# Hybrid GDN, MLA and MoE layer on one core: other PSUM banks for row transposes, an instruction order of its own for each engine in the mixing stage, and other places for small loads

### Which function is being tuned?

```python
h = rms_norm(x, norm_mix_w[l])
proj = h @ w_in[l]
q_a, k_a, v_a, z_a, a_a, b_a, c_q, c_kv, k_r = jnp.split(proj, split_pts, axis=-1)
o_a = gated_deltanet(q_a, k_a, v_a, z_a, a_a, b_a, conv_w[l], a_log[l], dt_bias[l], gdn_norm_w[l])
o_b = mla(c_q, c_kv, k_r, positions, q_norm_w[l], w_uq[l], kv_norm_w[l], w_ukv[l], mla_out_norm_w[l])
x = x + jnp.concatenate([o_a, o_b], axis=-1) @ w_out[l]
x = x + moe_ffn(rms_norm(x, norm_ffn_w[l]), router_w[l], router_b[l], w1[l], b1[l], w2[l], b2[l])
...
return rms_norm(x, norm_final_w)

# the expert of a block of tokens, in moe_ffn
hp = xb @ w1[e] + b1[e]
x_glu = jnp.minimum(hp[:, ::2], SWIGLU_LIMIT)
x_lin = jnp.clip(hp[:, 1::2], -SWIGLU_LIMIT, SWIGLU_LIMIT)
act = x_glu * jax.nn.sigmoid(SWIGLU_ALPHA * x_glu) * (x_lin + 1)
return act @ w2[e] + b2[e]
```

### What does the change do?

- Expert stage. In narrow items the rows of the next item are transposed into `pV[0]` and `pT[1]`, the overflow rows into `pV[1]`, and both halves of the activations into `pT[0]`; wide items keep their banks. TensorE's waits, and the order of the splits on ScalarE and VectorE, follow from that. In front of the loop the row splits come before the second weight unit's, and the loads of units 2 and 3 are issued after the first gather has landed.
- Mixing stage. `ORDER` becomes one list for each engine, with the turning steps cut into four and the overlaps into two, and some of TensorE's waits are placed later or put on another producer. TensorE starts when `w_uq` has landed; `w_ukv` and two constant loads are waited for at the key step.
- Output projection. Two small loads go to ScalarE's queue, and the first tile's copies and the first split of `w_out` are issued earlier.
- Final norm. The gain is loaded from ScalarE's queue instead of behind the 8 row loads, and the mean of tile i+1 is issued before the scaling of tile i.

```diff
@@ -799,7 +799,8 @@
 LEVELS = range(1, 6)
-_DELTA = (["rates", "scaled", "turn_k", "turn_q", "overlap", "x0"]
+_DELTA = (["rates", "scaled", "keys_turned", "scaled_keys_turned", "queries_turned", "scaled_queries_turned",
+           "overlap", "query_overlap", "x0"]
           + [f"{s}{n}" for n in LEVELS for s in ("y", "z")]
...
@@ -811,7 +812,11 @@
-_AHEAD = [4, 6, 7, 7, 9, 10, 13, 16, 17, 20, 21, 22, 24, 26, 27, 28, 29, 31, 31, 32, 32, 33, 33]
+_AHEAD = {
+    "tensor": [1, 1, 1, 2, 2, 2, 4, 5, 5, 8, 10, 13, 15, 16, 19, 20, 22, 24, 25, 26, 28, 28, 30, 31, 31, 33],
+    "vector": [0, 0, 0, 2, 4, 4, 4, 7, 7, 9, 9, 15, 17, 17, 20, 23, 23, 23, 25, 26, 29, 29, 29, 31, 31, 33],
+    "scalar": [0, 2, 2, 2, 2, 2, 2, 5, 5, 7, 12, 12, 15, 17, 20, 21, 21, 23, 26, 27, 28, 28, 28, 30, 30, 33],
+}
...
@@ -822,7 +827,7 @@
-ORDER = _merge(_DELTA, _ATTEND, _AHEAD)
+ORDER = {engine: _merge(_DELTA, _ATTEND, ahead) for engine, ahead in _AHEAD.items()}
...
@@ -893,6 +898,8 @@
+
+        LATER_WEIGHTS = 16 * (KKV + 2)
         weights_in, zeroed, pool_turn = sem("weights_in"), sem("mix_zeroed"), m.turn
...
@@ -957,7 +965,7 @@
             pe.wait_ge(zeroed, 3)
-            pe.wait_ge(weights_in, 16 * (KQ + KKV + 2))
+            pe.wait_ge(weights_in, 16 * KQ)
...
@@ -972,28 +980,33 @@
                     g = m.g[:, ds(t, 1), :].rearrange("p a h -> p (a h)")
-                    g_dve.wait(pe, "o", t, back=1)
                     g_act.wait(pe, "o1", t, back=1)
-                    g_dve.wait(pe, "S1", t, back=1)
                     for n, which in enumerate(("cum", "same", "first", "second")):
...
                     g_pe.mark(last, "rates")
+                    g_dve.wait(pe, "S1", t, back=1)
                     g_dve.wait(pe, "g_cum", t)
                     g_pe.mark(pe.matmul(gB[:], m.c("ones"), g_cum[:], start=True, stop=True), "decay")
-                if step == "turn_k":
+                if step == "keys_turned":
+                    g_dve.wait(pe, "o", t, back=1)
                     pe.wait_ge(in_loaded["k"], 16 * t + 16)
                     turn_heads(gC, k_in, "kT")
+                if step == "scaled_keys_turned":
                     g_dve.wait(pe, "kb", t)
                     turn_heads(gA, kb, "kbT")
-                if step == "turn_q":
+                if step == "queries_turned":
                     pe.wait_ge(in_loaded["q"], 16 * t + 16)
+                    g_dve.wait(pe, "diff", t)
+                    turn_heads(gB, q_in, "qT")
+                if step == "scaled_queries_turned":
                     g_dve.wait(pe, "qd", t)
-                    turn_heads(gB, q_in, "qT")
                     g_act.wait(pe, "kT", t)
...
                 if step == "overlap":
+                    g_act.wait(pe, "kT", t)
                     g_dve.wait(pe, "kbT", t)
                     per_head(gA, kT, kbT, "AT")
+                if step == "query_overlap":
                     g_act.wait(pe, "qT", t)
...
@@ -1002,13 +1015,12 @@
                     g_pool.wait(pe, f"LT{n}", t)
-                    g_act.wait(pe, "X", t) if n == 1 else g_dve.wait(pe, f"XT{n - 1}", t)
+                    g_act.wait(pe, "X", t) if n == 1 else g_dve.wait(pe, f"X{n - 1}", t)
                     per_head(gA, LT[n], X, f"Y{n}")
...
                     g_act.wait(pe, f"Y{n}", t)
-                    if n == 1:
-                        g_dve.wait(pe, "QKT", t)
+                    g_dve.wait(pe, "QKT" if n == 1 else f"XT{n - 1}", t)
                     if n < 5:
...
@@ -1021,11 +1033,10 @@
                         g_dve.wait(pe, "wT", t)
-                        g_act.wait(pe, "u", t)
                     else:
                         g_dve.wait(pe, "S0", t)
-                        g_act.wait(pe, "o0", t)
                     per_head(gC, wT, S, f"wS{j}")
+                    g_act.wait(pe, "o0" if j else "u", t)
                     per_head(gA, qdT, S, f"qS{j}")
...
@@ -1045,6 +1056,7 @@
                 if step == "keys":
+                    pe.wait_ge(in_loaded["z"], LATER_WEIGHTS)
                     a_dve.wait(pe, "out", t, back=1)
...
@@ -1255,7 +1268,7 @@
             for k in range(KKV):
-                act.dma_start(w_ukv[:, k, :], A["w_ukv"][k * P:(k + 1) * P, :]).then_inc(weights_in, 16)
+                act.dma_start(w_ukv[:, k, :], A["w_ukv"][k * P:(k + 1) * P, :]).then_inc(in_loaded["z"], 16)
...
@@ -1646,6 +1657,8 @@
         def _(act):
+            act.dma_start(gdn_w[:], A["gdn_norm"]).then_inc(mix_small, 16)
+            act.dma_start(mla_w[:], A["mla_norm"]).then_inc(mix_small, 16)
             for stages in (copy_act, mix_act, x_act, gate_act):
...
@@ -1696,15 +1709,19 @@
-            for i in range(5):
+            for i in range(2):
                 square_attn(i)
+            act.copy(gdn_s[0][:], m.gdn_o[:, 0, :])
+            square_attn(2)
             act.wait_ge(attn_n, 1)
-            copy_mixed(0, 0)
-            for i in range(5, NT):
-                square_attn(i)
+            copy_act.mark(act.copy(attn_s[0][:], m.attn_o[:, 0, :]), "copied")
+            square_attn(3)
+            split_weights(0, range(1))
             act.wait_ge(mix_small, 32)
             take_mixed(0, 0)
-            split_weights(0)
+            split_weights(0, range(1, 4))
+            for i in range(4, NT):
+                square_attn(i)
             split_bias()
...
@@ -1746,10 +1763,11 @@
             norm_attn(0)
-            mean_attn(1)
+            split_weights(0, range(1))
             dve.wait_ge(mix_small, 32)
             take_mixed(0, 0)
-            split_weights(0)
+            split_weights(0, range(1, 4))
+            mean_attn(1)
             dve.wait_ge(r_small, SMALL)
...
@@ -2005,6 +2023,12 @@
+        def turned(wide):
+            if wide:
+                return {"A": pT[0], "B": pT[1], "x0": pT[0], "x1": pT[1], "over": pT[0]}
+            return {"A": pT[0], "B": pT[0], "x0": pV[0], "x1": pT[1], "over": pV[1]}
+
...
@@ -2081,11 +2105,12 @@
             load_b1(e, 0)
-            for u in range(1, 4):
+            load_unit(e, 1)
+            sp.wait_ge(added[0], 16)
+            sp.sem_inc(sp_turn, 1)
+            for u in range(2, 4):
                 load_unit(e, u)
             pairs, rest = number_of_pairs(sp), number_of_rest_items(sp)
-            sp.wait_ge(added[0], 16)
-            sp.sem_inc(sp_turn, 1)
             load_next(1, False)
...
@@ -2222,27 +2247,28 @@
                 for k in range(4):
-                    last = pe.transpose(pT[bank][:, P * k:P * k + P], rows[:, 512 * half + P * k:512 * half + P * k + P], ident)
+                    last = pe.transpose(bank[:, P * k:P * k + P], rows[:, 512 * half + P * k:512 * half + P * k + P], ident)
                 x_pe.mark(last, f"x{half}")
...
                 for k in range(KD):
-                    last = pe.transpose(pT[bank][:, OVER * k:OVER * k + OVER], over_rows[:, P * k:P * k + P], ident[0:OVER, 0:OVER])
+                    last = pe.transpose(bank[:, OVER * k:OVER * k + OVER], over_rows[:, P * k:P * k + P], ident[0:OVER, 0:OVER])
                 ox_pe.mark(last, "over")
...
             pe.wait_ge(added[0], 16)
-            turn_x(0, 0)
-            turn_x(1, 1)
+            to = turned(True)
+            turn_x(0, to["x0"])
+            turn_x(1, to["x1"])
             pe.wait_ge(added[1], 16)
...
             pe.sem_inc(pe_turn, 1)
-            turn_over_x(0)
+            turn_over_x(to["over"])
             pe.wait_ge(made_ready, 16)
...
             def item(n, i, wide, then_wide, slot):
-                rest = not wide and not then_wide
+                rest, to = not wide and not then_wide, turned(wide)
                 if rest:
...
@@ -2258,10 +2284,8 @@
                             o_dve.wait(pe, "lo_B", i)
-                        if rest:
-                            ox_dve.wait(pe, "over", pairs)
                         e_dve.wait(pe, "act_A", n)
-                        turn_act(n, "A", 0)
+                        turn_act(n, "A", to["A"])
                     main_pe.mark(hidden(2 * c + 1, n, slot), f"h{c}")
...
@@ -2277,23 +2301,28 @@
                 pe.wait_ge(gathered[0], 16 * n + 16)
-                e_dve.wait(pe, "lo_A", n)
-                turn_x(0, 0)
+                if wide:
+                    e_dve.wait(pe, "lo_A", n)
+                if then_wide:
+                    o_dve.wait(pe, "y1", i)
+                turn_x(0, to["x0"])
                 if wide:
...
                     e_dve.wait(pe, "lo_B", n, back=1)
-                turn_x(1, 1)
+                turn_x(1, to["x1"])
+                if not wide:
+                    e_dve.wait(pe, "lo_A", n)
                 e_act.wait(pe, "y", n, back=1)
...
                     pe.wait_ge(gathered[1], 16 * i + 16)
-                    x_dve.wait(pe, "x0", n + 1)
                     pe.sem_inc(pe_turn, 1)
-                    turn_over_x(0)
-                x_dve.wait(pe, "x1", n + 1)
+                    turn_over_x(to["over"])
+                if wide:
```

(92 more changed lines are left out.)

2 lines of the change are left out of this document (removed).

### What did one profiled run look like?

One profiled execution on the slowest core, in us unless ns is written; L12 is line 12 of the kernel. 1 busy time (PEld: TensorE's weight loads), 2 busy tenths in 40 slices (PEclk: granted clock), 3 DMA queues, 4 the chain that ended last, 5 costly groups with the idle time before them and its releaser, 6 DMA issues. The chain is left out here.

```text
span 2728.6 us, 40386 instructions
## 1 busy us (share of the span) xinstructions
PE 2516.7 (92%) x13022; PEld 2067.6 (76%) x13022; DVE 1883.3 (69%) x2412; ACT 1350.5 (49%) x1717; POOL 362.5 (13%) x282
## 2 busy tenths in 40 slices
PE   7999799999997949999999999999999999999992
PEld 7888688888885737778778778778778778777771
DVE  4683355555556667777877877877887877887884
ACT  4452233333334205665665665565665665565663
POOL 1110111111112220110110111011011011011010
PEclk9999899999998969999999999999999999999996
DMA  4222200000004228877878877877977887887876
GB/s 124 66 86 85 69 16 15 15 15 15 15 4 133 92 96 289 286 263 273 286 245 279 299 246 256 311 251 251 318 254 237 312 265 238 288 268 253 284 267 247
DMA packets 233339, 519.34 MB, mean 190 GB/s; under 512 B 30048, under 2 KB 32352, under 8 KB 233296
## 3 DMA queue, kind: packets, MB, share of 16 engines
q1 hardware_dynamic: 216384, 475.06, 49.6%
q0 software_dynamic: 15040, 39.90, 6.2%
q10 hardware_dynamic: 1872, 3.83, 0.4%
HBM read 485.63 MB, written 43.32 MB: 194 GB/s over the span
## 5 line engine op out<-in xcount | busy, mean ns | idle before, releaser
L2455 DVE TENSOR_TENSOR w_lo<-raw,w_hi 128x2048 fp32r<-128x2048 f32 x400 | 899.8, 2287 | 166.1 <-ACT w_hi L2329 166.1
L2329 ACT CAST w_hi<-raw 128x2048 fp32r<-128x2048 f32 x400 | 744.5, 1907 | 37.6 <-DMA raw<-in_w 36.6
L2169 PE MATMUL eH<-w_hi,x_hi 128*128 128x512 f32 x1056 | 420.5, 398 | 0.0
L2170 PE MATMUL eH<-w_lo,x_hi 128*128 128x512 f32 x1056 | 420.4, 398 | 0.0
L2171 PE MATMUL eH<-w_hi,x_lo 128*128 128x512 f32 x1056 | 415.8, 394 | 0.0
L2133 POOL DMA_INDIRECT y<-act_y,main_places x33 | 61.6, 1865 | 1386.3 <-ACT act_y L2413 1058.6
L2169 PEld LDWEIGHTS eH<-w_hi,x_hi 128*128 128x128 f32 x1056 | 199.0, 188 | 48.1
L2171 PEld LDWEIGHTS eH<-w_hi,x_lo 128*128 128x128 f32 x1056 | 198.8, 188 | 48.0
L2170 PEld LDWEIGHTS eH<-w_lo,x_hi 128*128 128x128 f32 x1056 | 199.1, 189 | 45.3
L2169 PE MATMUL eY<-w_hi,act_hi 128*128 128x512 f32 x528 | 218.7, 414 | 7.6 <-DVE act_lo L2516 7.6
L2171 PE MATMUL eY<-w_hi,act_lo 128*128 128x512 f32 x528 | 208.9, 396 | 0.0
(11 more groups left out here) (426 smaller groups left out, 4572.5 us busy)
## 6 DMA issues: line engine op xcount, KB each, us to landing
raw<-in_w SPq DMA_DIRECT2D x402, 1024.0 KB, 6.9
const_sb<-in_w_in SPq DMA_DIRECT2D x32, 256.0 KB, 2.7
gdn_in<-gdn_o POOLq DMA_DIRECT2D x12, 512.0 KB, 3.8
gdn_o<-in_x SPq DMA_DIRECT2D x8, 512.0 KB, 3.8
x<-in_x SPq DMA_DIRECT2D x8, 512.0 KB, 4.0
h_rows<-h SPq DMA_DIRECT2D x8, 512.0 KB, 2.7
y<-x SPq DMA_DIRECT2D x8, 512.0 KB, 3.5
y_in<-y SPq DMA_DIRECT2D x8, 512.0 KB, 7.4
```

What stands on the lines that cost most here:

```text
L2169: pe.matmul(out, hi, w_hi[s][:, at:at + 512], start=start, stop=False)
L2170: pe.matmul(out, hi, w_lo[s][:, at:at + 512], start=False, stop=False)
L2329: hi_act.mark(act.copy(w_hi[u % SPLIT][:], raw[u % RAW][:]), f"u{u}")
L2455: lo_dve.mark(dve.tensor_tensor(w_lo[u % SPLIT][:], raw[u % RAW][:], w_hi[u % SPLIT][:].bitcast(F32), ALU.subtract), f"u{u}")
```

### How long did it take before?

| what | value |
| --- | --- |
| time, median of 3 runs | 2728.09 us (2726.51 to 2729.94) |
| the profiled execution's own time | 2730.44 us |
| its span in the trace | 2728.6 us |
| TensorE busy | 2516.7 us, 92% |
| TensorE weight loads | 2067.6 us, 76% |
| VectorE busy | 1883.3 us, 69% |
| ScalarE busy | 1350.5 us, 49% |
| mean granted TensorE clock | 0.969 of full speed |
| DMA | 519.34 MB, mean 190 GB/s |

### What was expected?

TensorE was taken to set the time in the expert stage. Gains of 25 (expert waits) + 8 (norm) + 5 (before the loop) + 4 (output projection) + 3 + 5 (mixing) = 50 us gave 2678, taken as 2680 us; range 2658 to 2704 us.

### Faster or slower?

Change in run time: -3.0%.

The changed kernel takes 2646.73 us (2646.13 to 2647.91, 4 runs) against 2728.61 us before (the median of 4 executions): a ratio of 0.9701, 95% interval 0.9684 to 0.9718.

What follows compares the result with a forecast made beforehand.

Steps and rivals of the forecast that it cites:

- the two largest waits of TensorE: Expert stage: overflow transposes held until the row split is read, row transposes until the activation split; new banks remove both.
- The 25 us: Expert stage: predicted gain from the new banks, 25 us of the 28.6 us of waits at overflow and row transposes.
- the 28.6 us that were counted as waits: Expert stage: TensorE's waits at the overflow transposes, 19.3 us, and the row transposes, 9.3 us.
- 24.1 us against 8: Mixing stage: 8 us forecast, 3 us from the first turn not awaiting later weights and 5 us from separate orders.
- 5 us for the whole loop: Mixing loop: TensorE is busy nearly throughout, so separate orders can give little, counted as 5 us.
- The wait that the prediction looked at: Mixing loop: TensorE's largest wait, for the softmax, 14.9 us in 8 turns.
- Splitting the wait for the weights: Mixing stage: the first turn no longer waits for later weights, 3 us.
- two waits: In front of the expert loop: TensorE waits 15.3 us for gathered rows, 6.1 us at overflow rows; 5 us counted.
- earlier copies and small loads: Output projection: TensorE waits 11.4 us there; these edits give 4 us.
- 9.2 us against 8: Final norm: with the gain early and means one ahead, it runs against 8 MB of loads and stores; 8 us counted.
- the gain of the compute chain: Final norm: 13 us from the compute chain, of which the prediction counted only 8 us.

### Why the time fell more than predicted

**The main cause.** Of the 82 us, 41 come from 16 narrow expert items that each became 2.59 us shorter (38.19 to 35.60 us; wide items stayed at 62.25 us), and 31 of these 41 come from the order in which ScalarE and VectorE do their splits, not from the new banks: so much came with the old banks in place, and the new banks added 10 us on top of the new order and nothing without it. With the old banks and the new order a narrow item took 36.23 us and the kernel 2655.8 us; with the new banks and the old order a narrow item took 38.19 us, as before, or 39.75 us with a clock dip, and the kernel 2704.5 us. The next largest part is the mixing stage, 24 us, half of it from the new order of its steps.

**The expert stage: right that TensorE's waits there go, wrong on what removes them, and too small.** The prediction credited the new banks with the two largest waits of TensorE (19.3 us at the overflow transposes, 9.3 us at the row transposes) and counted 25 us. The step that failed is the reading of a wait's releaser as a matter of banks. The overflow transposes waited for the row split, and that was late because VectorE had a 2.3 us weight split ahead of it and of the gate (the expert's activation step, which comes between); with the new order, which moves that split and nothing else from ahead of the row split, the wait was gone with the old banks too. And with the new banks and the old order TensorE got to the next points sooner, waited 0.48 us more to transpose the activations' second half and then 1.78 us instead of 0.48 us for its split, which stood behind 3.7 us of weight splits in ScalarE's list. The Trainium skill says in "TensorE: Matmul & The Clock Gate", section "Architectural detail: the array is 16× 32×32, not 1× 128×128", that ScalarE's and VectorE's queues are strictly first in, first out. The trace of the kernel with the new banks and the old order agrees: that transpose was ready at 1290.60 and ScalarE took it at 1293.61, after the two weight splits and the overflow rows.

**The size of that term.** The 25 us left out a third wait of the same narrow items, 0.48 us each and 7.6 us in all, which the view of the kernel before showed too, and the restarts. (Of the 28.6 us that were counted as waits, 3.0 us were one wait in the last item, so the 16 narrow items had 25.6.) The waits of a narrow item are 0.40 + 1.20 + 0.48 = 2.08 us; it became 2.59 us shorter. The other 0.51 us is about three restarts of 0.16 us, the overlap of neighbouring matmuls (0.39 us long, one each 0.23 us). That is an estimate, and the variants bear it out roughly: one wait of 0.45 us made an item 0.63 us longer, and one of 0.47 us a pair of items 0.55 us. It hides in busy time: the same 446 matmuls of a pair of items count 98.38 us before and 97.84 us after. The Trainium skill warns in "Perfetto Trace Analysis", section "Identifying the Most-Contended Engine", that the share of time in which matmuls are busy is no good measure of how near TensorE is to its limit; these two rows agree in that 0.54 us of the lost time was booked as busy. The prediction's 25 us should have been 41.4 us.

**The mixing stage: the largest miss next to it, 24.1 us against 8.** The second step that failed: the prediction took TensorE as busy nearly throughout and concluded that other orders can give little, 5 us for the whole loop. Before, TensorE was busy 59.7 of 64.5 us in a turn at full clock; after, 58.9 of 62.2: 1.5 of the 2.3 us were idle time. The wait that the prediction looked at, for the softmax (14.9 us in 8 turns), did go, but another as long came at the turning of the queries; what shrank were others, the wait for the turned probabilities above all, from 1.2 to 0.4 us in a turn at full clock. The row of that wait before, and then TensorE's rows in the mixing stage after:

```profile
PE pO L1099 <- DVE probsT L1235: 5.0, 8, 1.2
...
PE pS L1072 <- DVE qh L1227: 15.3, 8, 1.9
PE pO L1111 <- DVE probsT L1248: 3.1, 8, 0.4
PE bankT L1104 <- ACT probs L1323: 1.6, 8, 0.2
```

Splitting the wait for the weights gave 4.1 us (3 forecast), measured with the single wait put back. The new order gave 12.0 us, measured with the old list put back (2660.3 us). With TensorE's new list on all three engines the 7 later turns took 440.4 us against 439.8 us, so it is the order that counts and not that each engine has its own. The remaining 8 us are left for the narrower waits and the finer steps. This is by subtraction, and one row supports it: with the old list and the other edits a turn at full clock took 63.5 us, 1.0 us less than before. Which of these edits did it was not isolated.

**In front of the expert loop: right in size.** The prediction named two waits, 15.3 us for the gathered rows and 6.1 us at the overflow rows, and counted 5 us. TensorE's first expert matmul came 14.7 us after the stage's start instead of 20.7: 6 us. What ended was mainly the 6.1 us wait at the overflow rows, which fell to 0.6 us when the row splits came before the second weight unit; the wait for the gathered rows went only from 15.3 to 14.8 us. This is read from the two traces; neither move was tested alone.

**Output projection: the step missed.** 4 us were forecast from earlier copies and small loads, and 0.7 came. The first output matmul came 3.3 us sooner (10.6 us after the stage's start, not 13.9), and then it was given back: the wait for the second half of `w_out` grew from 1.8 to 2.0 us and came after a wait of 0.9 us for the second tile's copies that was not there before, and behind it the matmuls ran again 0.63 us long, at half the granted clock, from 825.1 to 828.6 us. Before, they ran at 0.40 us there. This is read from the two traces alone; in the timeline of the changed kernel:

```profile
818.48 0.66 PE L1556 MATMUL rT<-const_sb,gdn_s 128*128 128x128 f32 x4 [0.90 <-ACT attn_s L1684]
...
824.19 0.50 PE L1566 MATMUL pOut<-w_out_hi,mix_hi 128*128 128x512 f32 x1 [2.02 <-DVE w_out_lo L1752]
825.06 0.63 PE L1566 MATMUL pOut<-w_out_hi,mix_hi 128*128 128x512 f32 x1
```

**Final norm: near in size, not right in what then sets the time.** 9.2 us against 8. The first mean came 7.9 us sooner and the tiles took 13.4 instead of 16.3 us, and 1.6 us were lost behind the last tile. The prediction cut the gain of the compute chain from 13 to 8 us because loads and stores of 8 MB would set the pace. In the changed kernel the chain of work that ended last has one load in it, of 6.5 us at its start; from 2628.5 to 2640.5 us it passes between GpSimd's reciprocal root (shown as 1.5 us at a step, against 0.55 us before) and VectorE's scaling (1.28 us). That 8 us came close to 9.2 is in part luck. The squares had not all been ready since 2700 us either: before, ScalarE had the first at 2699 us and the last at 2709.2 us, as the gain landed.

### What carries over to other kernels?

When two buffers seem to block an engine, ask first when the reader of the buffer gets to its work: in a strictly ordered queue a 2.3 us job in front of a 0.6 us one that the bottleneck engine needs can look like a missing bank (here 1.2 us an item), and more banks alone moved the wait to the next point. Count all the waits of one repeated item, the small ones too, add about one overlap of the matmul pipeline (here 0.16 us) for each, and check the sum against the item's length.

### What was not expected of the hardware?

With the new banks and the old order every narrow item had a stall of TensorE of 1.78 us, with one of 0.48 us some 5 us ahead of it, in an otherwise full stretch of matmuls. In 9 of 16 items it was followed by a stretch at half the granted clock: the item's mean clock was 0.96 (1.2 GHz for a part of it, 2.4 GHz otherwise), and it took 39.75 us instead of 38.19 us. In the item from 1265.3 us the stall ended at 1295.18, the granted clock was 0.50 from 1295.7 to 1299.0, and it was 1.00 ahead of and behind that. So the stall cost 3.3 us there and not 1.8. In the kernel before, where the longest such wait inside the loop was 1.20 us, and in the changed kernel, all narrow items inside the loop were alike within 0.03 us. The length of the stall alone does not decide it: 7 equal stalls of 1.78 us were followed by no fall, nor was one of 2.1 us in the last item of a variant of the changed kernel with one VectorE split put back ahead of the gate, while the changed kernel's one wait, 1.85 us in its last item, was. What decides it stays open. The mixing stage shows the same picture. Every later turn of the changed kernel has a wait of 1.9 us about 14 us behind its start; in three of the 7 the granted clock fell right after it (at 370.9, 558.7 and 746.4 us), in four it did not. The turns take either 62.2 us (four of them) or 63.5 to 63.8 us (three), with nothing between, and the granted clock goes with it, as two neighbours show in busy time:

```profile
355.82:419.36 63.54, 60.45 (x461) 54.26 (x459) 37.78 (x64) 21.08 (x51) 12.10 (x9) 0.97 0.06 17
```

against 62.18 us at a granted clock of 1.00 for the turn from 419.36 to 481.54. In "TensorE: Matmul & The Clock Gate", section "What's actually happening", the Trainium skill ties the throttled state to idleness of the array; the figures above agree on the two levels, and where the clock fell inside the expert loop it fell after a stall, but with 7 of 16 equal stalls followed by no fall they do not show that the stall is enough.
